# Dense attention on eight cores: copying a head's output sums out of PSUM in two halves

### What does this kernel compute?

```python
def causal_block_attention(q, k, v):      # q, k: (B,S,8,96), v: (B,S,8,64)
    def block_fn(args):
        i, qi = args                      # one block of 128 queries
        tq = i * Q_BLOCK + jnp.arange(Q_BLOCK)
        logits = jnp.einsum('bqhd,bkhd->bhqk', qi, k).astype(jnp.float32) * scale
        logits = jnp.where((kpos[None, :] <= tq[:, None])[None, None], logits, -jnp.inf)
        p = jax.nn.softmax(logits, axis=-1)
        return jnp.einsum('bhqk,bkhd->bqhd', p, v.astype(jnp.float32))
```

### Which lines change?

The order gets a new step "ol" in each dense tile, behind the PV of the last key block that the lower four query blocks need (the 8th of 16 in M=0, the 24th of 32 in M=1). There VectorE copies columns 0 to 511 and counts up a semaphore of its own, `ol_done`. The copy at the end of the head is left with columns 512 to 1023. The next head's first PV, two matmuls of 512 columns, waits before the lower one for `ol_done` and before the upper one for `oc_done`. The DMA that fetches row 64 waits for both.

```diff
@@ value(k), in order_attention
-            free_for[f] = (p, last_use.get(p))
+            free_for[f] = (p, last_use.get(p), lo_use.get(p, last_use.get(p)))
             last_use[p] = ("o", f + 1)
-        p, ready = free_for[f]
+            if kind == "b":
+                lo_use[p] = ("l", O.nth("l") + 1)
+            else:
+                lo_use.pop(p, None)
+        p, ready, ready_lo = free_for[f]
         if kind != "f" or last:
-            O.add("PV", kind, k, load, M, h, f, unit, first, last, p, ready)
+            O.add("PV", kind, k, load, M, h, f, unit, first, last, p, ready, ready_lo)
+        if kind == "b" and unit[0] == block(8 * M + 3, 1):
+            O.add("ol", k, p, O.so_far("d"))
@@ TensorE, PV
-                    if first or kind == "f":
+                    if kind == "f" or first and kind == "n":
                         pair_ready(q, ready)
...
                         for lo, hi in halves(i0):
                             stop = last or (lo < 4 and n == lo_last[M])
+                            if first:
+                                pair_ready(q, ready if lo else ready_lo)
                             mm = e.matmul(...)
@@ VectorE
+                elif k == "ol":
+                    _, g, p, d = t
+                    q.wait_ge(pv_done, g + 1)
+                    q.wait_ge(fm_done, 2 * (d - NOSB + 1))
+                    if d >= NOSB:
+                        q.wait_ge(den_in[(d - NOSB) % 2], 16 * ((d - NOSB) // 2 + 1))
+                    e.tensor_copy(out=osb[d % NOSB][:, 0:512], in_=pairs[p][0:65, 0:512]).then_inc(ol_done, 1)
@@ VectorE, oc
                     if kind == "b":
-                        e.tensor_copy(out=osb[d % NOSB], in_=pairs[p][0:65, :]).then_inc(oc_done, 1)
+                        e.tensor_copy(out=osb[d % NOSB][:, 512:1024], in_=pairs[p][0:65, 512:1024]).then_inc(oc_done, 1)
@@ SyncE, oc
+                    if kind == "b":
+                        q.wait_ge(ol_done, d - n_div + 17 if M else d + 1)
```

More of the change, by code:

```diff
@@ L307, in order_attention @@
     last_use = {}
+    lo_use = {}
     free_for = {}
@@ L521, in build_program @@
         s_full, e_done, ma_done, mb_done, pv_done = sem("s_full"), sem("e_done"), sem("ma_done"), sem("mb_done"), sem("pv_done")
+        ol_done = sem("ol_done")
         oc_done, den_in, rc_done, rd_out, fm_done = sem("oc_done"), [sem(f"den_in{i}") for i in range(2)], sem("rc_done"), sem("rd_out"), sem("fm_done")
@@ L803, in pair_ready @@
             if ready:
-                q.wait_ge(e_done if ready[0] == "e" else oc_done, ready[1])
+                q.wait_ge({"e": e_done, "o": oc_done, "l": ol_done}[ready[0]], ready[1])
         def head_buf(load):
@@ L852, in pe_a @@
                 elif k == "PV":
-                    _, kind, g, load, M, h, f, unit, first, last, p, ready = t
-                    if first or kind == "f":
+                    _, kind, g, load, M, h, f, unit, first, last, p, ready, ready_lo = t
+                    if kind == "f" or first and kind == "n":
                         pair_ready(q, ready)
```

### What did one profiled run look like?

The page is one execution under the profiler, slowest core; times in us unless marked ns, Lnnn a source line. Parts: engine busy times, 40 slices in busy tenths (PEclk is TensorE's granted clock), DMA queues, the critical chain, the costliest instruction groups (busy, mean ns, idle before and its releaser), DMA issues.

```text
span 1434.7 us, 23137 instructions; the slowest of 8 cores (1423.7 to 1434.7 us)
## 1 busy us (share of the span) xinstructions
PE 1255.0 (87%) x6975; PEld 603.6 (42%) x7064; DVE 576.5 (40%) x1002; ACT 737.3 (51%) x1358; POOL 304.4 (21%) x320
## 2 busy tenths in 40 slices
PE   2857987888887788778999999998999999999998
PEld 1334444444443334444433333454444444444443
DVE  6425455445542244999511112264411411311420
ACT  4536555645555887667999999643301300300310
POOL 4133152151150124584411011232000000000000
PEclk9989999999998987888999999999999999999999
DMA  9972953854546954252765645589712002002001
GB/s 199 185 93 89 150 101 93 150 101 111 75 74 138 171 159 120 75 170 57 159 127 110 128 87 95 173 249 226 117 45 73 1 31 87 0 30 88 1 30 59
DMA packets 112534, 151.57 MB, mean 106 GB/s; under 512 B 40192, under 2 KB 84224, under 8 KB 111648
## 3 DMA queue, kind: packets, MB, share of 16 engines
q1 hardware_dynamic: 83136, 109.23, 32.2%
q0 software_dynamic: 29280, 40.87, 16.3%
HBM read 130.03 MB, written 45.96 MB: 123 GB/s over the span
## 4 chain that ended last, share of the span: by engine, by line
PE 69%; ACT 8%; issue 6%; DVE 6%; DMA 5%; POOL 2%; SPq 2%; another core or an unknown queue 1%; ACTq 0%; DVEq 0%; POOLq 0%
PE pp L922 15%; PE pp L932 15%; PE pp L849 8%; PE pp L884 8%; PE pp L716 4%; PE pp L702 4%; PE pp L724 3%; PE pp L903 2%; PE pp L788 2%; DMA arena<-xr 2%; ACT arena L1054 2%; ACT arena L1063 1%; ACT arena L977 1%; POOL arena L1454 1%; DMA h_d<-arena 1%
## 5 line engine op out<-in xcount | busy, mean ns | idle before, releaser
L1063 ACT ACTIVATE arena<-pp,arena 128x1024 bf16<-128x1024 f32 (+7 forms) x384 | 295.6, 919 | 31.6 <-PE pp L849 27.9
L1089 ACT ACTIVATE arena<-pp 128x512 f32<-128x512 f32 x128 | 76.4, 597 | 315.3 <-PE pp L922 313.6
L922 PE MATMUL pp<-arena 128*128 128x512 bf16 x1003 | 222.3, 381 | 1.1
L932 PE MATMUL pp<-arena 128*128 128x512 bf16 x1004 | 220.6, 379 | 1.0
L849 PE MATMUL pp<-arena 96*128 96x512 bf16 (+3 forms) x640 | 187.8, 362 | 23.3 <-ACT arena L1063 12.9
L884 PE MATMUL pp<-arena 128*65 128x512 bf16 (+3 forms) x640 | 189.4, 365 | 16.9 <-DVE arena L1309 10.8
L1454 POOL TENSOR_TENSOR arena<-arena 64x512 bf16<-64x512 f32 x64 | 99.9, 1562 | 288.6 <-DMA arena<-rd_d 282.6
L922 PEld LDWEIGHTS pp<-arena 128*128 128x128 bf16 x1024 | 100.5, 98 | 122.0 <-issue 2.2
L932 PEld LDWEIGHTS pp<-arena 128*128 128x128 bf16 x1024 | 100.0, 98 | 121.0
L1358 DVE TENSOR_TENSOR arena<-arena 128x512 bf16<-128x512 f32 x128 | 88.7, 693 | 136.5 <-ACT arena L1089 136.5
L1294 DVE TENSOR_TENSOR arena<-arena 128x128 bf16<-128x128 bf16 x128 | 39.7, 315 | 220.2 <-ACT arena L1063 220.1
(11 more groups left out here) (151 smaller groups left out, 1452.7 us busy)
## 6 DMA issues: line engine op xcount, KB each, us to landing
arena<-xr SPq DMA_DIRECT2D x48, 512.0 KB, 8.4
arena<-w_ff POOLq DMA_DIRECT2D x16, 1024.0 KB, 15.5
arena<-rd_d SPq DMA_DIRECT2D x32, 256.0 KB, 4.0
h_d<-arena SPq DMA_DIRECT2D x16, 512.0 KB, 8.5
arena<-h_d SPq DMA_DIRECT2D x16, 512.0 KB, 3.5
out<-arena SPq DMA_DIRECT2D x16, 512.0 KB, 2.6
vf_d<-arena SPq DMA_DIRECT2D x128, 32.5 KB, 5.6
va_d<-arena SPq DMA_DIRECT2D x8, 520.0 KB, 13.0
```

Source lines behind the costliest of these rows:

```text
L922: mm = e.matmul(ps[b], lhsT=W13[:, kk, f * 128:(f + 1) * 128], rhs=hnT4[:, c, kk, :], start=(kk == 0), stop=(kk == 7))
L932: mm = e.matmul(ps[b], lhsT=hid3[:, f, j * 128:(j + 1) * 128], rhs=w2_rows(f)[:, half * 512:(half + 1) * 512], start=(f == 0), stop=(f == 31))
L1063: e.activation(out=pf[:, i0 * 128:1024], in_=pairs[p][:, i0 * 128:1024], func=AF.Exp, scale=rkB3[:, n, h:h + 1]).then_inc(e_done, 1)
L1089: e.activation(out=rl[n % 2], in_=ps[b], func=AF.Relu).then_inc(free[b], 1)
```

### How fast was the old version?

| what | us |
|---|---|
| median of 3 runs | 1440.76 (1439.15 to 1441.96) |
| profiled execution, its own time | 1436.25 |
| its span on the slowest core | 1434.7 |
| TensorE matmul busy | 1255.0 (87%) |
| ScalarE busy | 737.3 (51%) |
| VectorE busy | 576.5 (40%) |
| the 16 copies of line 1309, 65x1024 each | 1.22 each |

### What was predicted before the run?

TensorE's fixed order makes scores wait behind PV for the border copy, 10.8 us idle over 13 borders; ScalarE paces M=1. Savings of 5 + 1.5 us, rounded down to 6 us, gave 1435 us, range 1430 to 1440.5.

### Faster or slower?

Faster: a run takes 0.63% less time than it did.

The kernel after takes 1432.17 us, the median of 12 runs, beside 1440.49 us for 12 runs of the kernel before. The ratio is 0.9937 (95% interval 0.9921 to 0.9953), so about 9 us (7 to 11 us) are gone.

A forecast was written before the change was run, and what follows sets the result against it.

The forecast's parts named there:

- the 6 us of the sum: Whole kernel: 5 us from M=0 plus 1.5 us from M=1, rounded down for borders waiting for a mask or load.
- Half the copy is left for the border, 0.69 us: Head's end: only the upper 512 columns remain to copy, taking 0.69 us, so the copy ends 0.5 us sooner.
- About 0.7 us less at each of seven borders of M=0, 5 us: Borders of M=0: copy ends 0.5 us sooner and the 0.2 us lower PV runs under it; 5 us over some 7.
- Of the 3.6 us that TensorE waits for the copy in M=1, 1.5 us are gained: Borders of M=1: ScalarE sets the pace, so only 1.5 us of TensorE's 3.6 us idle time was counted.
- A shorter gap may keep the clock up, a few us more: PV pairs after borders take 1.03 or 0.59 us; a shorter gap may avoid half clock, possibly a few us more.
- The early copy falls into VectorE's idle time: VectorE: early copy and about 0.15 us of extra instruction fit idle time; a mask behind may be late under 0.7 us.
- the way to 1444 us by late masks: M=0: early copy delays masks up to 0.7 us in each of 8 heads, plus clock drops; slower had chance 0.07.

### Why the time fell by 9 us, and where the forecast was right and wrong

Words used here: a border is where one head of dense attention ends and the next begins; PV are the matmuls that add the product with V, which wait at a border for the copy of the last head's sums out of PSUM. The stage M=0 has eight heads of 16 key blocks, M=1 eight of 32. A period is the time from the copy at one head's end to the next one's.

The main cause: TensorE's idle gap at the border between two heads made its granted clock fall to half, 1.2 GHz, at some borders, and closing the gap keeps it at 2.4 GHz. In the two traces at one border of M=1, the gap of 0.59 us behind a 1.22 us copy was followed by 3.3 us in which a pair of 512-column matmuls took 0.97 to 1.06 us instead of 0.59 us; with the change there is no gap and no slow pair. Over all 8 cores the clock fell behind 27 of 80 borders before and 5 with the change (the last four periods of M=0, the first six of M=1), and just the periods with a fall are long: 28.0 us instead of 26.9 in M=1, 12.9 us instead of 11.1 in M=0. With the copy left whole and the gap filled with matmuls that only wrote the same scores again, the kernel took 0.9953 of the time before (0.9936 to 0.9971), 6.8 us less, beside 0.9937 (0.9921 to 0.9953), 9.1 us less, for the change itself. The intervals overlap, so how much the shorter wait adds to this in the whole time isn't resolved; the traces show it in M=0 alone. In the profiled pair these stretches got 5.7 us shorter, of which some 1.5 us are the shorter wait.

- **The direction and the size.** The forecast was 1435 us, 1430 to 1440.5, faster; measured 1432.17 us. The fall of 8 to 9 us is larger than the 6 us of the sum. That the time lies near the middle of the range is in part luck: the sum took its 6 us from shorter waits, which gave some 1.5 us in the trace, and the clock, which stood outside the sum, made up for it.
- **Half the copy is left for the border, 0.69 us.** Right: 0.69 us measured. The Trainium skill, "VectorE: DVE Perf Modes", section on the TRN2 errata, gives 120 cycles plus one for each column (without a perf mode) at 0.96 GHz for PSUM to SBUF; by it a copy of 1024 columns is 1.19 us and one of 512 is 0.66 us, estimates. The traces agree within 5% (1.22 and 0.69 us).
- **About 0.7 us less at each of seven borders of M=0, 5 us.** The mechanism was right, the size was not. The chain from the copy's start to the next scores did get 0.87 us shorter (2.07 us to 1.20 us), but an undisturbed head went from 11.1 to 10.7 us only, 0.4 us. ScalarE, which idled 0.29 us behind the copy before, now works without a hole from 522.6 to 531.8 us, so but for 0.37 us at a head's start it has no idle time left to give up. Over the last four periods some 1.5 us of the 3.1 us measured are the shorter wait (0.38 us each); the rest is that 5 instead of 11 of 32 periods were slow.
- **Of the 3.6 us that TensorE waits for the copy in M=1, 1.5 us are gained.** This is the step that failed. In M=1 ScalarE sets the pace, and a wait of TensorE without a fall of the clock costs nothing: heads without a fall take 26.9 us before and after. The gain there is 2.6 us over seven periods, and the copy's length has no part in it that can be seen: with the whole copy and the gap filled the seven took 185.4 us, no more than with the change (185.7). One third of the heads (16 of 48) took 28.0 us, 1.15 us more, as at half clock TensorE can't keep ScalarE fed (busy 1.70 and 1.44 us in two stretches of 2 us behind the border, 2.00 with the change); 16 x 1.15 / 8 cores is 2.3 us, and none is left. The last period, 24.9 us before, took 24.2 us with the change and 24.1 with the gap filled, but 24.4 us too with the whole copy kept in M=1 and the change in M=0 alone, so most of that difference is scatter. With the change in M=1 alone the seven periods took 185.7 us instead of 188.4, again without any head under 26.6 us.
- **A shorter gap may keep the clock up, a few us more.** It was named, and left out of the sum. It should have been the largest term: in the profiled pair it is some 4 of the 5.7 us, and the trace had pairs of 1.03 us right behind the copy to count.
- **The early copy falls into VectorE's idle time, and the way to 1444 us by late masks.** In M=1 this held: TensorE's waits for masks took 0.9 us a core before and 0.8 after. In M=0 the masks did get later, though it cost less than the clock gave. Over the last four periods TensorE waited for them 0.2 us a core before and 1.35 us after (1.1 us with the change in M=0 alone), and each of the 5 clock falls left with the change stands behind a mask that kept TensorE waiting 0.85 to 1.30 us at the end of a head. The early place of the copy is not the whole reason, as with both halves copied at the head's end it was 1.0 us, and with the whole copy and the gap filled 0.5 us; what makes these masks late was not separated. Over M=0's first three periods the wait for masks went from 3.7 to 5.5 us a core, and they took 40.3 us, 38.6 before. On the slowest core the mask that was late by 5.9 us stood behind copies that waited for a table's DMA (6.4 us; 3.1 us before); with the whole copy and the gap filled one was late by 7.6 us behind such a wait of 7.8 us. With the change in M=0 alone the three took 36.5 us, and with the change in M=1 alone 40.7 us, so these three periods vary from run to run, and no cost of the early copy shows in them.
- **Accounting.** Over the mean of the cores, M=1 gives 2.6 us, the last four periods of M=0 3.1 us, the first three take back 1.7 us: 4.0 us, as the mean span has (1427.6 to 1423.6 us). The profiled pair thus shows less than the medians do; the 1.7 us are scatter by the 36.5 us and 40.7 us just named.

With the change in M=1 alone, and in M=0 alone, the kernel took 0.9977 of the time in either case (0.9962 to 0.9993, and 0.9960 to 0.9994). Either stage alone gives about 3.3 us; with their intervals the sum of 6.6 us doesn't contradict the 9.1 us. The mean span of the cores fell by 3.7 and 4.6 us.

What stays open is why the clock falls at some borders and not at others. Before the change the border at 811 us of core 0 was followed by a head of 26.94 us and the one at 838 us by one of 28.01 us, though the wait for the copy and the two of 0.35 us ahead of it were the same at both, as at all 48 borders of M=1. And what part of the 9 us in the whole time the shorter wait has by itself was not measured beyond the 0.4 us for a head of M=0. The change and the filled gap were timed in two series, so which of them gains more isn't known either; filling the gap on top of the change was not tried.

### What carries over to other kernels?

Where TensorE waits a fraction of a microsecond at a regular point, read the durations of the matmuls behind the wait before pricing it: if the same shape takes twice as long there, the wait costs the slow stretch (here 1.15 us for a head of M=1 and 1.8 us for one of M=0) and not its own length. Where another engine sets the pace, count only what starves that engine: the 0.59 us waits of M=1 cost nothing where the clock held. Free the accumulator that is finished early, or fill the gap with repeated matmuls to see in one run what the clock alone is worth. Read this border by border over all cores, as a fall does not come each time.

### What did the runs show of the hardware?

- A wait of 0.59 us behind a copy out of PSUM, after two of 0.35 us for ScalarE, was followed by a granted clock of 0.50 for 2 us and 0.68 for the next 2. I hadn't expected so short a gap to matter. The fall did not follow each time: the same waits stood at all 48 borders of M=1, and 16 of them had it behind them. The Trainium skill, "TensorE: Matmul & The Clock Gate", section "Loop structure matters more than you think", shows a VectorE copy out of PSUM as something that "doesn't break PE warmth". There the next matmuls follow immediately. This case differs, since here they wait for the copy: in M=1, 16 of 48 heads behind such a wait were slow, 0 of 48 without it.
- A gap cut down and split counted for little in M=1: with both halves copied at the head's end 0.07 us remained before the lower PV and 0.22 us before the upper one, and the clock fell behind 2 of 48 borders. In M=0 0.44 to 0.50 us and 0.22 us remained, and it fell behind 10 of 32. Whether it was the shorter sum or the split that helped was not tried.
- Repeated matmuls in a gap cost nothing that can be seen here: ScalarE was busy 2.00 of 2 us in the stretches on both sides, and the kernel with them was the faster one.
